# Four attention places of the mixer moved from the wide steps to the narrow ones

### Which function is being tuned?

```python
DILATED_BRANCHES = ((128, 1), (512, 4), (2048, 16))

def _dilated_branch(q, k, v, rel_bias, window, dilation):
    ...
    s = jnp.einsum('bhrnqd,bhrnkd->bhrnqk', qb * dh ** -0.5, kw) + bias[None, :, None, None]
    s = jnp.where(valid, s, NEG_INF)
    m = jnp.max(s, axis=-1, keepdims=True)
    e = jnp.exp(s - m)
    denom = jnp.sum(e, axis=-1, keepdims=True)
    o = jnp.einsum('bhrnqk,bhrnkd->bhrnqd', e, vw) / denom
    lse = (m + jnp.log(denom))[..., 0]
    ...
    return o, lse

def _dilated_attention(q, k, v, rel_bias):
    ...
    for window, dilation in DILATED_BRANCHES:
        o_i, lse_i = _dilated_branch(q, k, v, rel_bias, window, dilation)
        ...
    w = jax.nn.softmax(jnp.stack(lses), axis=0)
    o = jnp.sum(w[..., None] * jnp.stack(outs), axis=0)
    ...
```

### What does the change do?

`FIRST_BIG` goes from 8 to 12: the four places of dilation 4 with 128 keys go through `attend` instead of `attend_big`. The narrow steps become 32 instead of 16, the wide steps 24 instead of 32. A place of 128 keys has four narrow steps of two heads, where it had two wide steps of four heads. The planned start of the wide steps, `BIG_AT`, follows from the number of narrow steps and goes from 681.5 to 757.5. The two waits on `big_stored` are for a constant 16, since each of the four buffers is now stored once only.

```diff
@@ -1864,7 +1864,7 @@
         v_slot = {a: n for n, a in enumerate(v_order)}
-        FIRST_BIG = NT
+        FIRST_BIG = NT + 4
         units = []
         for m, p in enumerate(places[:FIRST_BIG]):
             for par in range(2):
@@ -2052,7 +2052,7 @@
                         for b in range(4):
-                            sp.wait_ge(big_stored[b], 16 * len(range(b, MERGES - FIRST_BIG, 4)))
+                            sp.wait_ge(big_stored[b], 16)
@@ -2900,7 +2900,7 @@
                         if m - 4 < MERGES:
-                            dve.wait_ge(big_stored[i % 4], 16 * (i // 4))
+                            dve.wait_ge(big_stored[i % 4], 16)
                         else:
                             dve.wait_ge(merged_done, m - 4 - MERGES + 1)
```

### What did one profiled run look like?

The page is one execution under the profiler, slowest core; times in us unless marked ns, Lnnn a source line. Parts: engine busy times, 40 slices in busy tenths (PEclk is TensorE's granted clock), DMA queues, the critical chain, the costliest instruction groups (busy, mean ns, idle before and its releaser), DMA issues. The chain is left out here.

```text
span 4621.1 us, 48902 instructions
## 1 busy us (share of the span) xinstructions
PE 4034.1 (87%) x19603; PEld 2371.2 (51%) x19603; DVE 1553.6 (34%) x2854; ACT 940.1 (20%) x1968; POOL 344.4 (7%) x300
## 2 busy tenths in 40 slices
PE   5994873889897984999997799999896999999999
PEld 2443652334474541444443446875785444444788
DVE  0002656998982321000001233445564200000001
ACT  3001332112132321222221321222352300000001
POOL 0001010000001102100101111111003000000000
PEclk7996886889898986999998699999877999999999
DMA  4211102243105215989995632221323211111110
GB/s 147 73 62 62 37 21 82 104 173 128 62 12 146 101 59 196 339 330 334 339 336 219 214 104 75 82 97 53 82 68 111 68 53 45 37 37 37 47 34 37
DMA packets 310675, 536.09 MB, mean 116 GB/s; under 512 B 50692, under 2 KB 126676, under 8 KB 308174
## 3 DMA queue, kind: packets, MB, share of 16 engines
q1 hardware_dynamic: 290286, 469.83, 30.0%
q0 software_dynamic: 15584, 55.10, 3.0%
q10 hardware_dynamic: 4608, 8.39, 0.5%
HBM read 451.93 MB, written 81.34 MB: 115 GB/s over the span
## 5 line engine op out<-in xcount | busy, mean ns | idle before, releaser
L3084 PE MATMUL en_bank<-en_hT,en_up 128*128 128x512 f32 x1408 | 604.7, 592 | 3.0 <-ACT en_hT L3153 3.0
L3084 PEld LDWEIGHTS en_bank<-en_hT,en_up 128*128 128x128 f32 x1408 | 267.4, 190 | 339.5 <-issue 336.3
L340 PE MATMUL p1ps<-p1w,hT 128*128 128x512 f32 (+1 forms) x768 | 299.8, 553 | 11.5 <-DMA p1w<-w_in 11.5
L1642 DVE TENSOR_SCALAR ex_y<-ex_y,ex_entry 128x1024 f32<-128x1024 f32 x32 | 41.1, 1284 | 639.7 <-PE ex_y L1562 639.7
L1546 PE MATMUL ex_a<-ex_w,ex_xT 128*128 128x512 f32 x512 | 228.8, 600 | 6.2 <-ACT ex_xT L1613 6.2
L916 PE MATMUL ch_side<-ch_w,hT 128*128 128x512 f32 x512 | 228.2, 607 | 3.0 <-DMA ch_w<-w_in 3.0
L340 PEld LDWEIGHTS p1ps<-p1w,hT 128*128 128x128 f32 x768 | 145.0, 191 | 166.3 <-issue 166.3
L1562 PE MATMUL ex_y<-ex_w,ex_actT 128*128 128x512 f32 x512 | 228.1, 599 | 0.7 <-ACT ex_actT L1625 0.7
L1546 PE MATMUL ex_b<-ex_w,ex_xT 128*128 128x512 f32 x512 | 225.0, 592 | 0.0
L3210 DVE TENSOR_TENSOR en_region<-en_wide,en_bank 128x512 f32<-128x512 f32 x44 | 28.3, 684 | 578.5 <-ACT en_wide L3171 578.5
L2125 PE MATMUL mx_bank<-mx_chunks,mx_region 128*128 128x512 f32 x384 | 180.9, 627 | 0.0
(11 more groups left out here) (485 smaller groups left out, 5679.4 us busy)
## 6 DMA issues: line engine op xcount, KB each, us to landing
ex_w<-exp_w SPq DMA_DIRECT2D x96, 2048.0 KB, 13.9
ch_w<-w_ada SPq DMA_DIRECT2D x12, 2048.0 KB, 8.6
mx_x<-proj_padded SPq DMA_DIRECT2D x96, 256.0 KB, 3.7
ch_w<-ada_w SPq DMA_DIRECT2D x8, 2048.0 KB, 8.4
en_up<-w_gate SPq DMA_DIRECT2D x22, 512.0 KB, 4.0
en_up<-w_up SPq DMA_DIRECT2D x22, 512.0 KB, 5.2
p1w<-w_in SPq DMA_DIRECT2D x5, 2048.0 KB, 10.9
proj<-p1out POOLq DMA_DIRECT2D x5, 2048.0 KB, 12.1
```

What stands on the lines that cost most here:

```text
L340: last = nc.tensor.matmul(ps[t][:, 0:width], hT[:, k, t * P:(t + 1) * P], w[b][:, k, 0:width], start=k == 0, stop=k == KD - 1)
L1642: nc.vector.tensor_scalar(y[b][:, :], y_ps[:, :], entry[b][:, 2:3].bitcast(F32), None, ALU.mult).then_inc(y_ready, 1)
L3084: last = nc.tensor.matmul(bank[4 * (f % 2) + 2 * s + c][:, :], w_up[f % 2][:, s, k, :], hT[:, k, c * CH:(c + 1) * CH], start=k == 0, stop= ...
```

### How fast was the old version?

| | |
|---|---|
| time, median of 3 runs | 4622.61 us (4614.76 to 4622.81) |
| time of the profiled execution | 4622.81 us |
| its span | 4621.1 us |
| TensorE (PE) busy | 4034.1 us, 87% |
| VectorE (DVE) busy | 1553.6 us, 34% |
| ScalarE (ACT) busy | 940.1 us, 20% |
| GpSimd (POOL) busy | 344.4 us, 7% |
| mean granted clock | 0.914 |

### What happened to the run time?

Run time went up by 0.57%.

| | before | after |
|---|---|---|
| time, median | 4621.72 us (4614.76 to 4622.81, 6 runs) | 4647.41 us (4635.76 to 4658.19, 6 runs) |
| ratio, 95% interval | | 1.0057 (1.0041 to 1.0073) |
| profiled execution: time, span | 4622.81, 4621.1 us | 4643.63, 4641.9 us |

The change makes the kernel slower: a ratio of 1.0057 is 26.3 us, with the interval 19 to 34 us. 4630 was forecast.

The account below looks back on a forecast made before the run. A chain TensorE - VectorE - ScalarE - TensorE sets the pace: 19 us tail, about 2.5 table loads, 31 for eleven steps, about 3 start make 56 against 46.3, 10 more; less 3, net about +7: 4630 us, range 4618 to 4643.

Parts of the forecast that it names:

- the length of a narrow step: Narrow step of 128 keys: built as 2.8 us, with two transposes and two score products about 1.2; eleven give 31.
- The chain: At the end of the mixer no engine is full; TensorE, VectorE, ScalarE, TensorE in turn set the pace.
- the tail of the scan as free room: After the last narrow exponential: 17.2 us, mostly idle; five periods at 3.8 to 3.9, 19 us, to the fifth exponential.
- The way to a gain that was named: Narrow steps at 2.4 us, five absorbed by the scan tail: saves about 8 us, 4614 us; faster by over 0.2% 0.15.
- the start of the wide steps: From the last of the new narrow steps to the first 256-key exponential: about 3 us.
- the wide pipeline, once more empty: At the start of the remaining wide steps: the pipeline, empty again, gives back about 3 us in its first two steps.
- The rest keeps its length: Merging and the last block keep their length; nothing later hides the difference, as all engines meet at a barrier.
- The rival: Bare narrow steps: the low granted clock makes them long; if raised, a step takes 2.7 us; no chance given.

### Why the prediction had the direction right and the size wrong

It was forecast that moving the four places from wide to narrow steps makes the kernel slower, by 7 us to 4630, because sixteen narrow steps cost more than the eight wide ones that they replace. The direction was right, with little weight behind it: slower by over 0.2% had a chance of 0.43, and no change beyond 0.2% one of 0.42. The measured loss is 26 us (ratio 1.0057, interval 1.0041 to 1.0073), and 4647 us lies above the range of 4618 to 4643.

**The main cause.** Eight wide steps of 128 keys took 29 us, 3.9 each once running. Sixteen narrow steps of half the heads took their place, and each costs almost as much as a wide one: 3.57 us where nothing else runs, 57 us for sixteen. A place of eight heads costs 4 x 3.57 = 14.3 us in narrow steps and 2 x 3.89 = 7.8 in wide ones. With the sixteen steps put behind the scan, where nothing runs beside them, the kernel took 1.0066 of before, about the same loss; so it comes from the steps themselves.

**The step of the sum that failed first: the length of a narrow step.** It was built as 2.8 us, of which 1.2 for two transposes and two score products. Those took 2.0 us. A float32 product of this kernel is two MATMUL records and a transpose is one: the two score products were four records in 1.23 us, the two transposes 0.6, and mask and exponentials wait for both, and for the pipeline's end. Eleven steps (one slowed by the table loads) came to 40.4 us instead of the 33.3 put down, 7.1 us more. The chain was read rightly: mask and maximum 0.9, exponentials 0.62, each engine idle until the one before it ends.

**Why half the heads don't take half the time.** Two things, each about half of the 6.5 us that a place loses. With a second score bank and the scores issued ahead of the values, TensorE had no gap and the step fell from 3.57 to 2.71 us: 0.86 a step, 3.4 a place, is waiting in a loop with only one step in flight. The other part is TensorE's own issue, 4 x 2.71 = 10.8 us a place against 7.8. Most of it is in the scores, whose contraction is over 64 rows. A wide step alternates the heads of both parities, which lie on different row halves of the array and write different banks, and its eight records issue in 1.24 us. A narrow step has heads of one parity only, on one half and into one bank, and its four take 1.23. That the records of the two halves overlap in the first form is the reading of these times; halves and banks change together, and no run parts them. By the Trainium skill, TensorEngine Tiling (Array Packing), Overview, a dimension of 64 or less allows a twofold tiling and up to twice the speed. The traces agree: 0.155 us a record when the halves alternate and 0.31 when they don't. That four narrow steps ask more of TensorE than two wide ones was not in the sum. In the whole stretch TensorE has the same 559 instructions before and after, and is busy with them for 80.9 us before and 98.5 after.

**The second step that failed: the tail of the scan as free room.** The 17.2 us between the last 64-key exponential and the first wide one were called mostly idle, and five steps put at 19 us. They took 27.9. It was ScalarE that idled there; TensorE was busy for 15.8 of the 18 us. The new steps put their own TensorE work among the scan's products, which wait behind it in the one in-order stream, so the output of the last scan came at 3387.09 instead of 3375.07. TensorE's waits for exponentials are the small part: in the tail with the new steps it was idle for 1.5 of 28 us. Moving the steps out of the tail cost only 3.9 us more: that is all that the tail hid. (These 27.9 us were at the low clock throughout; in two other profiled kernels, where the clock fell some microseconds later, the same five steps took 24.4 and 24.5, still 5 more than put down.) With the narrow steps packed closer, so that all 32 stood among the delta rule's steps, the end of the scan moved on to 3429.38 and the kernel still took 1.0042 of before. The way to a gain that was named, steps of 2.4 us and five of them absorbed by the tail, thus failed on both counts. With one place moved, four steps that the tail should have taken, the tail grew from 17.2 to 30.3 us, and the ratio was 1.0024.

**The third: the start of the wide steps.** About 3 us were put from the last narrow exponential to the first 256-key one; it was 6.6. The first wide scores stand behind the last narrow step's values, and 256-key products at the lower clock take 2.2 us before VectorE can begin.

**Right:** the wide pipeline, once more empty, gave back 2.3 us (3 forecast), and the last block kept its length. In the profiled execution the sum by its terms was 8.9 (tail), 7.1 (steps), 3.6 (start) and 0.7 (fill) us short, 20.3 in all. Its terms make 6 us where it said 7, by rounding up; with them that is the 26.3 that were timed.

**"The rest keeps its length" held on average only.** In the profiled executions before and after, a merging place took 13.35 us at a granted clock of 0.75 or 10.14 at 1.00, and after the change two of the first five were of the short kind, 6.4 us less. That is why the profile shows 20.8 us, and it may be a part of why executions of the changed kernel lie 22 us apart. No run shows it as an effect of the change: in the six other profiled kernels none to two of the first five places were of the short kind, and in three of them single places took other lengths, from 11.7 to 14.8 us.

The rival, that the low clock alone makes the narrow step long, was tried by filling TensorE's gaps with products of no use. The clock stayed at 0.50 and the step at 3.57 us. How long a narrow step is at the upper level stays open.

### What carries over to other kernels?

Before work is moved from a wide form into a narrow one that is meant to slip into gaps, take the price of a step from a chain: count every instruction record of the same shape in the profile, one after the other, and ask what the narrow form loses in pairing on TensorE. A gap of one engine is no room for a step that also needs another: look at the engine that is busy there. Here ScalarE idled in a tail of 17 us, TensorE was nearly full, and the tail hid 3.9 us of work. If narrow steps must run bare, two score banks help only with the order of issue that fills the wait (3.57, 3.43 with the bank alone, 2.71 with both).

### What did the runs show of the hardware?

- TensorE was recorded busy for 30.00 of 30 us, with products and transposes back to back, and the granted clock stayed at 0.50, the level of 1.2 GHz. The Trainium skill, TensorE: Matmul & The Clock Gate, Part 1, says that "the default state is throttled, and activity releases the throttle"; if activity is the busy time that the profile counts, this trace doesn't agree.
- Merging places with the same work took 13.35 or 10.14 us, within one execution, at a granted clock of 0.75 and 1.00.
- Eight score records with a contraction of 64 took 1.24 us when they alternated between the row halves and two banks, and four on one half and into one bank took 1.23. Both at a granted clock of 0.50.
